# Moving the last weight split of a projection behind the root (ScalarE) and between two norms (VectorE)

## The edit

On both engines the call of ahead for a stage's last block no longer splits a block. ScalarE splits it behind the first root of the hand-over, ahead of the squares of the second norm; VectorE between post_norm and pre_norm. "out" and "down" are the stages concerned.

```diff
@@ ScalarE
-            def ahead(s, c, i):
+            def ahead(s, c, i, split=True):
                 for group in s.ended(c - 1):
                     take_rows(group)
                 m = s.m0 + c + 2
                 if i is not None:
                     split_hi(At(m, i, s.body), At(s.n0 + c + 2, i, s.body))
-                elif m < SLOTS:
+                elif split and m < SLOTS:
                     split_hi(At(m), At(slot_of[m]))
...
+                    last = s.n * s.body - 1
                     for c in range(s.n * s.body):
-                        ahead(s, c, None)
+                        ahead(s, c, None, c < last)
...
                     root()
                     if s.m1 < SLOTS:
+                        split_hi(At(s.m1 + 1), At(slot_of[s.m1 + 1]))
                         nxt = plan[plan.index(s) + 1]
                         squares(nxt.gap)
@@ VectorE
-            def ahead(s, c, i):
+            def ahead(s, c, i, split=True):
                 for group in s.ended(c - 2):
                     take_mods(group)
...
-                elif m < SLOTS:
+                elif split and m < SLOTS:
                     split_lo(At(m), At(slot_of[m]))
...
+                    last = s.n * s.body - 1
                     for c in range(s.n * s.body):
-                        ahead(s, c, None)
+                        ahead(s, c, None, c < last)
...
                     post_norm()
                     if nxt:
+                        split_lo(At(s.m1 + 1), At(slot_of[s.m1 + 1]))
                         pre_norm(half + 1, nxt.name != "rwkv")
```

## What the kernel has to compute

```python
mods = jnp.einsum('bd,lde->lbe', jax.nn.silu(c), prm['ada_w']) + prm['ada_b'][:, None]
for i in range(DEPTH):
    sh1, sc1, g1, sh2, sc2, g2 = [m[:, None, :] for m in jnp.split(mods[i], 6, axis=-1)]
    u = rmsnorm(x, prm['norm_g'][i, 0]) * (1 + sc1) + sh1
    o = mixer(u)                       # its last step is a projection ("out")
    x = x + g1 * rmsnorm(o, prm['norm_g'][i, 1])
    u = rmsnorm(x, prm['norm_g'][i, 2]) * (1 + sc2) + sh2
    o, fb = conv_ffn(u, ...)           # projections "gu", then "down"
    x = x + g2 * rmsnorm(o, prm['norm_g'][i, 3])
```

## The kernel as it stood

| | |
|---|---|
| time, median of 3 runs | 3830.72 us (3828.28 to 3835.18) |
| span of the profiled execution | 3831.3 us |
| TensorE matmul busy | 3480.1 us (91%) |
| VectorE busy | 1557.9 us (41%) |
| ScalarE busy | 1286.4 us (34%) |
| loads of weights and ada_w (queue 1) | 308.58 MB, 27.2% of the DMA engines |
| chain that ended last | PE 84%, DVE 8%, issue 3%, DMA 2%, ACT 2% |

### Its profile

One profiled execution on the slowest core, in us unless ns is written; L12 is line 12 of the kernel. 1 busy time (PEld: TensorE's weight loads), 2 busy tenths in 40 slices (PEclk: granted clock), 3 DMA queues, 4 the chain that ended last, 5 costly groups with the idle time before them and its releaser, 6 DMA issues.

```text
span 3831.3 us, 76444 instructions
## 1 busy us (share of the span) xinstructions
PE 3480.1 (91%) x33328; PEld 3223.4 (84%) x33328; DVE 1557.9 (41%) x2167; ACT 1286.4 (34%) x2024; POOL 339.0 (9%) x686
## 2 busy tenths in 40 slices
PE   4998999989789989999698599898999989899996
PEld 3997999979549879998488488877999979799996
DVE  1435443231351254433534744455443244354422
ACT  2223443222442244432423322223443222344421
POOL 1000000000121000000001432200000000000000
PEclk9999999999995899999699699999999999899997
DMA  4554223353203342243332000024223343222221
GB/s 156 157 150 157 82 81 96 106 158 105 72 1 117 101 142 82 82 115 96 114 99 60 19 20 15 17 63 138 82 82 95 106 154 106 68 70 82 80 79 47
DMA packets 450247, 350.01 MB, mean 91 GB/s; under 512 B 14652, under 2 KB 417100, under 8 KB 449596
## 3 DMA queue, kind: packets, MB, share of 16 engines
q1 hardware_dynamic: 439776, 308.58, 27.2%
q0 software_dynamic: 9616, 35.34, 2.9%
q10 hardware_dynamic: 608, 2.36, 0.2%
HBM read 333.44 MB, written 12.79 MB: 90 GB/s over the span
## 4 chain that ended last, share of the span: by engine, by line
PE 84%; DVE 8%; issue 3%; DMA 2%; ACT 2%; POOL 1%; POOLq 0%; DVEq 0%; ACTq 0%
PE ps L610 59%; PE ps L950 6%; PE ps L876 3%; PE ps L878 2%; PE ps L877 2%; PE ps L676 2%; DMA raw<-in_ada_w 1%; PE ps L705 1%; DVE XMf L1905 1%; PE ps L738 1%; PE ps L621 1%; PE ps L803 1%; DVE XMl L1909 1%; PE ps L633 1%; PE ps L750 1%
## 5 line engine op out<-in xcount | busy, mean ns | idle before, releaser
L1661 DVE TENSOR_TENSOR SL<-raw,SH 128x1024 fp32r<-128x1024 f32 x408 | 500.5, 1227 | 1539.4 <-ACT SH L1264 1539.4
L1264 ACT ACTIVATE SH<-raw 128x1024 fp32r<-128x1024 f32 x408 | 432.2, 1060 | 1592.5 <-PE ps L610 1353.4
L610 PE MATMUL ps<-Uh,SH 128*128 128x288 f32 x3744 | 806.1, 297 | 1.4 <-DVE GP L2136 1.0
L610 PE MATMUL ps<-Ul,SH 128*128 128x288 f32 x3744 | 801.5, 296 | 0.0
L610 PE MATMUL ps<-Uh,SL 128*128 128x288 f32 x3744 | 801.4, 296 | 0.0
L610 PEld LDWEIGHTS ps<-Uh,SH 128*128 128x128 f32 x3744 | 602.2, 189 | 18.3 <-issue 16.8
L610 PEld LDWEIGHTS ps<-Ul,SH 128*128 128x128 f32 x3744 | 603.2, 189 | 0.0
L610 PEld LDWEIGHTS ps<-Uh,SL 128*128 128x128 f32 x3744 | 603.2, 189 | 0.0
L610 PE MATMUL ps<-Hh,SH 128*128 128x288 f32 x1792 | 390.8, 300 | 2.4 <-DVE Hl L1896 2.4
L610 PE MATMUL ps<-Hl,SH 128*128 128x288 f32 x1792 | 383.9, 296 | 0.0
L610 PE MATMUL ps<-Hh,SL 128*128 128x288 f32 x1792 | 383.9, 296 | 0.0
(11 more groups left out here) (405 smaller groups left out, 4669.2 us busy)
## 6 DMA issues: line engine op xcount, KB each, us to landing
raw<-in_ada_w SPq DMA_DIRECT2D x176, 512.0 KB, 4.4
raw<-in_f_w_gu SPq DMA_DIRECT2D x176, 512.0 KB, 3.7
raw<-in_f_w_down SPq DMA_DIRECT2D x64, 448.0 KB, 3.8
raw<-in_a_w_in SPq DMA_DIRECT2D x48, 512.0 KB, 5.2
raw<-in_f_w_down SPq DMA_DIRECT2D x32, 512.0 KB, 4.1
raw<-in_b_w_qkv SPq DMA_DIRECT2D x24, 512.0 KB, 4.5
raw<-in_r_w_rkv SPq DMA_DIRECT2D x24, 512.0 KB, 4.1
PRE<-in_ada_w SPq DMA_DIRECT2D x4, 2048.0 KB, 25.9
```

The source lines that it names most:

```text
L610: mm = pe.matmul(ps[:, b + h, 0:TH], w, a[:, k, h * TH:(h + 1) * TH], start=on, stop=off)
L1264: copy = lambda out, in_: act.activation(out, in_, ACT.Copy)
L1661: dve.tensor_tensor(SL[:, m.mod(2)], raw[:, n.mod(4)], SH[:, m.mod(2)].bitcast(F32), ALU.subtract)\
```

## Forecast, written ahead of the run

TensorE was taken to wait, not lack work, between half layers: six hand-overs with late modulation blocks cost +51 us, the seventh gains 1 us, sum +50 us. Predicted 3880 us, between 3862 and 3897; slower 0.94.

## On the chip

Change in run time: +1.3%.

The kernel with the change took 3882.55 us (median of 4 runs, 3876.26 to 3885.5) against 3832.95 us (3828.28 to 3837.15): a ratio of 1.0132, 95% interval 1.0117 to 1.0147, slower by 49.6 us. This lies 2.6 us above the forecast of 3880 us and inside its range.

What follows compares the result with a forecast made beforehand.

Steps and rivals of the forecast that it cites:

- The saving: ScalarE's split ahead of the last square and output copy at a hand-over: removing it saves about 1.06 us, seven times.
- The start of the loads: SyncE's fourth of sixteen modulation blocks, twelve queued behind: issued after VectorE's moved split, 14.4 us late.
- Thirteen us: Late ada_w loads to the tenth block: 4.8 us for the first, about 1.3 us each more, 13 us against 18.8.
- 8.6 us a hand-over: Six hand-overs with modulation blocks: 14.4 + 13 - 18.8 = 8.6 us later at each, +51 us.
- The way to a faster kernel: Delayed loads covered by the norm's own work: only seven times 1.06 us remain, 3823 us; chance of faster 0.03.

## Review

### Why the prediction was right

**The main cause.** The change made the kernel 49.6 us slower because VectorE's split of a weight block, now behind all residual adds, is also what frees that block's slot in the load ring. At six of the seven hand-overs between half layers SyncE's next load, the fourth of sixteen ada_w blocks, and twelve more behind it stood waiting for this slot: at the first hand-over they began 17.0 us after the last projection matmul and not 2.4 us. TensorE takes these blocks in turn with the sums of squares of the next norm, so the sums waited too. With ScalarE's half of the change kept and VectorE's split put where VectorE waits anyway, 4.7 us after that matmul, the kernel took 3824.0 us, 0.998 of the time before (0.9969 to 0.9991). With VectorE's split alone moved between the norms, and ScalarE's left where it was, it took 3885.3 us. The whole of the loss hangs on the place of VectorE's split.

**The saving was forecast as 1.06 us at each of seven hand-overs.** From the last projection matmul to the first reciprocal it was 1.06 us at five (2.86 to 1.80), and 0.89 and 0.74 us at the first two: there VectorE stood idle for 0.20 and 0.23 us just ahead of the reciprocal, which it reached without a pause at the others; why stays open. The seventh hand-over, which has no ada_w blocks, gained its 1.06 us and nothing was lost.

**The start of the loads was forecast 14.4 us late.** Counted from the end of the projection it was 17.0 less 2.4, 14.5 us, at the first hand-over, and 13.8 to 14.1 us at the other five. SyncE's queue is a list in order: with one entry that waits, the next twelve don't begin, though the three slots behind it were free since 315.8 us, when TensorE had used the first three blocks. The Trainium skill, page "DMA: Bandwidth & Descriptors", says in a note of its section "Anatomy of one DMA — SWDGE (gpsimd) path" that a wait for a semaphore is done by the issuing sequencer before the DMA is dispatched, not by the DMA engines. For the loads here, which SyncE issues, the trace agrees, with the split ending at 330.20 us (328.98 and 1.22) and the first issue at 330.23.

**Thirteen us were estimated from the first issue to the tenth block.** At the first hand-over it was 14.0 us (330.23 to 344.20), against 18.8 us before, when the early start left time that the blocks spent waiting for use. The estimate took 4.8 us for the first landing and 1.3 us for each more. In fact the first came in 3.72 us, 1.1 us less, but the tenth took 6.36 us from its own issue, with loads ahead of it still in flight, and the eighth to tenth blocks were used 1.9 and 2.2 us apart. The errors cancel in part and leave 1.0 us.

**8.6 us a hand-over were forecast, 51 us in six.** The measured ones are 7.5 to 9.4 us, together 50.7 us by the trace; less 1.06 us at the seventh this is 49.7, and the measured times differ by 49.6 us. The mechanism was as forecast, but that the total agrees so closely is in part luck: the first hand-over, from which the 8.6 us were worked out, lost 9.4 us, and the other five lost 8.3 us on average. At the one before the RWKV stage, where a store of X was in flight beside the loads, the second norm lost 13.2 us and 3.1 us came back behind it, which the forecast did not have.

**The way to a faster kernel was that the loads hide behind the norm's own work, 3823 us.** That is what the kernel with VectorE's split behind the first reciprocal showed (3824.0 us), with the slot freed 2.2 us later than in the kernel before: there is slack for that, but not for 14.5 us. With the split in the middle of the post norm, which frees the slot 11.2 us after the matmul, the kernel took 3848.4 us, between the two. That work between the norms would cost by itself is excluded: a subtraction of the same size put there, with the split itself behind the first reciprocal, left the time at 3826.6 us, and VectorE still waited 5.29 us behind it.

**What stays open.** How much would be lost if TensorE took the ada_w blocks behind all sums and not between them was not tried. The spans of the two profiled executions differ by 2.6 us more than their hand-overs; 1.0 us of it lies ahead of the first hand-over, and no run shows why.

### What to carry to other kernels

An operation that is moved off the critical path is also a consumer: before it is put later, look up what its completion releases, and what stands behind that release in a queue that is served in order. Here a split of 1.2 us, moved to where its own time is hidden, held back thirteen loads of 512 KB; put into a wait of 1.49 us earlier on, it gave the saving of about 1 us a hand-over that the move could bring. Read such a price by place: the queue took 27% of the DMA engines' time on average over the span before, and yet TensorE's waits for its ada_w loads rose from 40.4 to 95.9 us.

### What the hardware showed

The landing time of a 512 KB load went with what else was in flight: 3.72 us for the first after the pause at the first hand-over, 6.36 us for the tenth block there, and 9.7 us in the median for the four beside the 2304 KB store of X. The DMA view of the kernel after, 330 to 346 us (GB/s in 40 slices; then issues, KB each, median us to landing):

```profile
GB/s 0 0 20 174 205 287 389 358 379 410 389 430 369 430 379 399 440 369 369 389 266 143 266 287 307 287 338 348 297 389 399 338 369 369 430 399 369 379 277 358
...
raw<-in_ada_w SPq DMA_DIRECT2D x11, 512.0 KB, 5.5
```

In the kernel before, with pauses in between, the median to landing was 4.8 us. TensorE's granted clock fell with the longer idle time: from the end of the last projection matmul of the first hand-over to the end of its first pair of tiles it was 0.82 before and 0.73 after (columns: us, busy us of each engine with instructions, granted clock, DMA share, GB/s), kernel before:

```profile
312.30:359.30 47.00, 33.21 (x328) 24.91 (x327) 29.76 (x44) 17.79 (x29) 0.88 (x4) 0.82 0.59 191
```

and kernel after:

```profile
313.30:370.40 57.10, 35.20 (x329) 24.98 (x327) 29.79 (x44) 17.81 (x29) 0.91 (x4) 0.73 0.49 157
```

These stretches hold time at both levels, 1.2 and 2.4 GHz; the eight matmuls that spread the roots took 1.18 us at the first norm of this hand-over, soon after a run of projection matmuls, and 2.15 us at the second, behind TensorE's waits for loads (2.16 us in the kernel before). The part of the hand-over behind the second reciprocal was no longer for this (9.78 us before, 9.75 us after). Ahead of that reciprocal, the fourth block's eight matmuls took 1.08 us and the tenth's 0.64 us; what the lower clock adds to the time between the reciprocals was not separated.
